# VectorE makes the low halves of more weight units, and makes them one turn later

### What is the reference?

```python
def rglru_mixer(u_x, u_gate, conv_w, conv_b, wa, ba, wx, bx, lam):
    xc = conv(u_x, conv_w) + conv_b                  # 4 taps, per channel
    r, ig = sigmoid(xc @ wa + ba), sigmoid(xc @ wx + bx)   # 8 blocks of 96 channels
    log_a = -8 * r * softplus(-lam)
    a, b = exp(log_a), sqrt(-expm1(2 * log_a)) * (ig * xc)
    h = scan(h -> a * h + b)                         # over the 512 tokens
    return h * gelu(u_gate)

for i in range(2):
    proj = rmsnorm(h, g[i]) @ w_in[i]                # w_in: units INA.. and INB..
    tok = rglru_mixer(...) if i == 0 else diff_attention(...)
    mo = memory_attention(q_mem, k_mem, v_mem)       # q_mem: units QMA, QMB
    h = h + concat(tok, mo) @ w_out[i]               # w_out: units OUTA.., OUTB..
    h = h + hier_moe(rmsnorm(h, g_ffn[i]), ...)      # top 2 of 16 experts
out = rmsnorm(h, final_g)
```

### Which lines change?

`low_by_dve` now also names units 10, 11 and 17 to 19. In the recurrence VectorE makes the low half of unit 5+c-1 in turn c (c from 1 to 7), where it made that of unit 5+c (c from 0 to 4). GpSimd no longer makes those of units 10, 11 and 17 to 19; VectorE makes the last three between its part of the experts and `overflow`. ScalarE makes the high half of unit 13 (OUTA+2) after the memory attention of layer 0, where it made it inside.

```diff
--- before.py
+++ after.py
@@ -65,7 +65,12 @@
 
 
 def low_by_dve(n):
-    return INA + RING <= n < QMA
+    return INA + RING <= n <= OUTA or INB <= n < INB + RING
+
+
+def dve_lows(n):
+
+    return sum(low_by_dve(k) for k in range(INA, n + 1))
 
 
 def pool_lows(n):
@@ -571,10 +576,6 @@
             for n in range(INA, INA + RING):
                 low(n)
             for c in range(RB):
-                if c == RB - 3:
-                    low(QMA)
-                if c == RB - 2:
-                    low(OUTA)
                 put_chunk(c)
             low(OUTA + 1)
             low_cat(0)
@@ -584,8 +585,6 @@
             up_low_part(0, 0)
             powers(2)
             expert_rows(0)
-            for n in range(INB, INB + RING):
-                low(n)
             overflow_rows(0)
             powers(3)
 
@@ -855,8 +854,6 @@
                         result(i - 2)
                     if 2 <= i < 2 + done:
                         high_cat(L, i - 2)
-                    if i == 2 + done and L == 0:
-                        high(OUTA + 2)
                 act.wait_ge(m_oev, MS + MS * L)
                 high_cat(L, done)
 
@@ -1008,6 +1005,7 @@
             recurrence()
             q_jobs()
             memory_attention(0)
+            high(OUTA + 2)
             high(OUTA + 3)
             up_high_part(0, 0)
             norm_ffn(0)
@@ -1095,6 +1093,12 @@
                 dve.wait_ge(up_high, 2 * e + 1 + 2 * NE * L)
                 dve.tensor_tensor(up_lo[e % SLOTS][0], up_raw[e % SLOTS][0], up_hi[e % SLOTS][0].bitcast(F32),
                                   ALU.subtract).then_inc(up_low[0], 1)
+
+            def low(n):
+
+                dve.wait_ge(unit_hi, split_before(n) + 1)
+                dve.tensor_tensor(part(ring_lo, n), part(ring, n), part(ring_hi, n).bitcast(F32), ALU.subtract
+                                  ).then_inc(unit_lo_dve, 1)
 
             def mean_square(n, t):
                 dve.wait_ge(n_sq, t + 1 + NORM_BASE[n])
@@ -1174,11 +1178,8 @@
                         conv(c)
                     if 1 <= c <= RB:
                         decay(c - 1)
-                    if INA + RING + c < QMA:
-                        n = INA + RING + c
-                        dve.wait_ge(unit_hi, split_before(n) + 1)
-                        dve.tensor_tensor(part(ring_lo, n), part(ring, n), part(ring_hi, n).bitcast(F32), ALU.subtract
-                                          ).then_inc(unit_lo_dve, 1)
+                    if 1 <= c and INA + RING + c - 1 <= OUTA:
+                        low(INA + RING + c - 1)
 
             def squares_of(b):
                 O = Osb[b % 2]
@@ -1453,6 +1454,8 @@
             norm_ffn(0)
             routing(0)
             experts_dve(0)
+            for n in range(INB, INB + RING):
+                low(n)
             overflow(0)
             norm(3, hnT, "mix1", lambda t: combine(0, t))
             diff_attention()
@@ -1491,7 +1494,7 @@
             def unit(n, k=KC):
 
                 if low_by_dve(n):
-                    pe.wait_ge(unit_lo_dve, n - INA - RING + 1)
+                    pe.wait_ge(unit_lo_dve, dve_lows(n))
                 else:
                     pe.wait_ge(unit_lo, pool_lows(n))
                 return [r[:, n % RING, :].rearrange("p (k n) -> p k n", k=k) for r in (ring_hi, ring_lo)]
```

### What does the profiler show before the change?

How to read it: one execution, slowest core, us unless ns; L and a number is a source line. 1 busy time by engine, 2 the same in 40 slices (tenths; PEclk the granted TensorE clock), 3 DMA queues, 4 the chain that set the end, 5 groups by cost and what they waited for, 6 DMA issues and landing times.

```text
span 999.9 us, 10377 instructions
## 1 busy us (share of the span) xinstructions
PE 833.0 (83%) x3928; PEld 605.3 (61%) x3928; DVE 452.6 (45%) x651; ACT 471.7 (47%) x694; POOL 417.9 (42%) x257
## 2 busy tenths in 40 slices
PE   4899996699779999994399999875899389999970
PEld 3666654478567667662277897553578267676740
DVE  1657788634525545331700002755624545554416
ACT  4436656732135666553412224875623146565621
POOL 2510022233035766655414332785341146767531
PEclk8999997799989999997599999976899689999995
DMA  7222225112548999957125322000011759999826
GB/s 284 85 85 91 76 84 186 49 64 85 211 157 301 340 373 356 362 204 301 57 74 213 109 100 77 9 1 1 22 43 56 267 194 341 354 371 361 312 89 241
DMA packets 35667, 174.58 MB, mean 175 GB/s; under 512 B 8320, under 2 KB 10016, under 8 KB 19360
## 3 DMA queue, kind: packets, MB, share of 16 engines
q1 hardware_dynamic: 23600, 152.10, 41.2%
q0 software_dynamic: 9984, 19.13, 5.4%
q10 hardware_dynamic: 2032, 2.67, 0.8%
HBM read 164.82 MB, written 24.25 MB: 189 GB/s over the span
## 4 chain that ended last, share of the span: by engine, by line
PE 61%; DVE 13%; ACT 9%; DMA 6%; POOL 5%; issue 5%; SPq 1%; DVEq 0%; POOLq 0%; ACTq 0%; PEldq 0%
PE ps L1512 28%; PE ps L1806 18%; PE ps L1707 7%; DMA ring<-in_units 4%; PE ps L1768 3%; POOL ring_low L493 2%; ACT ring_high L721 2%; DVE arena L1139 2%; DMA arena<-expert_rows 1%; DVE h L1390 1%; PE ps L1525 1%; ACT L797 1%; DVE arena L1166 1%; PE ps L1662 1%; POOL hnT_low L505 1%
## 5 line engine op out<-in xcount | busy, mean ns | idle before, releaser
L493 POOL TENSOR_TENSOR ring_low<-ring,ring_high 128x2048 fp32r<-128x2048 f32 (+1 forms) x22 | 97.3, 4428 | 120.9 <-ACT ring_high L721 96.5
L1512 PE MATMUL ps<-expw,memT 128*128 128x512 f32 x256 | 115.3, 593 | 0.6 <-ACT memT L947 0.6
L1512 PE MATMUL ps<-expw_low,ring_high 128*96 128x512 f32 (+1 forms) x256 | 105.6, 412 | 7.7 <-issue 3.7
L1512 PE MATMUL ps<-hnT_low,ring_high 128*96 128x512 f32 (+1 forms) x256 | 100.7, 393 | 0.0
L1512 PE MATMUL ps<-expw_low,ring_low 128*96 128x512 f32 (+1 forms) x256 | 100.7, 393 | 0.0
L721 ACT ACTIVATE ring_high<-ring 128x2048 fp32r<-128x2048 f32 (+1 forms) x27 | 48.1, 1785 | 80.7 <-DMA ring<-in_units 80.3
L1806 PE MATMUL ps<-ring_high,arena_low 128*128 128x512 f32 x240 | 81.9, 410 | 2.9 <-DVE arena_low L1316 2.9
L537 POOL TENSOR_TENSOR expw_low<-expw,arena_low 128x2048 fp32r<-128x2048 f32 x12 | 61.8, 5153 | 38.8 <-ACT arena_low L701 38.8
L1512 PEld LDWEIGHTS ps<-expw,memT 128*128 128x128 f32 x256 | 46.3, 190 | 47.4 <-issue 47.2
L1806 PE MATMUL ps<-expw_low,arena_low 128*128 128x512 f32 x176 | 71.4, 406 | 0.0
L1806 PE MATMUL ps<-arena_low 128*128 128x512 f32 x192 | 65.2, 412 | 4.7 <-DVE arena_low L1316 4.7
(11 more groups left out here) (258 smaller groups left out, 1899.4 us busy)
## 6 DMA issues: line engine op xcount, KB each, us to landing
expw<-in_experts SPq DMA_DIRECT2D x76, 1024.0 KB, 9.9
ring<-in_units SPq DMA_DIRECT2D x31, 1024.0 KB, 5.0
ring<-in_experts SPq DMA_DIRECT2D x20, 1024.0 KB, 8.0
arena<-expert_rows SPq DMA_DIRECT2D x16, 512.0 KB, 7.0
xs_rows<-arena SPq DMA_DIRECT2D x8, 512.0 KB, 11.9
h<-in_x SPq DMA_DIRECT2D x4, 512.0 KB, 10.2
out<-xs_all SPq DMA_DIRECT2D x4, 512.0 KB, 2.6
bias_rows<-hnT ACTq DMA_DIRECT2D x6, 192.0 KB, 6.1
```

The costliest lines, as they stand in the source:

```text
L493: pool.tensor_tensor(part(ring_lo, n), part(ring, n), part(ring_hi, n).bitcast(F32), ALU.subtract).then_inc(unit_lo, 1)
L1512: ins = mm(dst, lhsT, rhs, start=(k == 0), stop=(k == len(pairs) - 1))
```

### How long did it take before?

| what | value |
|---|---|
| median of three runs | 1000.45 us (997.8 to 1001.48) |
| profiled execution, its time and its span | 1001.62 us, 999.9 us |
| busy: PE, DVE, ACT, POOL | 833.0, 452.6, 471.7, 417.9 us |
| shares of the chain that ended last: PE, DVE, ACT, DMA, POOL | 61%, 13%, 9%, 6%, 5% |
| POOL `ring_low`, 22 operations | 97.3 us busy, 4428 ns each |
| ACT `ring_high`, 27 operations | 48.1 us busy, 1785 ns each |
| ACT `ring_high` of unit OUTA+2, inside the memory attention | starts at 194.03 us, 1.93 us |
| output projection starts (first L1707 of the chain) | 202.81 us |

### Did it help?

New time over old: 0.984, so faster.

The changed kernel takes 984.52 us (984.24 to 984.85, 4 runs) where the kernel before took 1000.97 us beside it (997.8 to 1001.79, 4 runs): a ratio of 0.984, 95% interval 0.982 to 0.986. Measured again on another occasion it took 985.34 us (983.25 to 985.87, 4 runs), a ratio of 0.984 (0.981 to 0.987). The profiled spans are 999.9 us before and 982.8 us after.

What follows compares the result with a forecast made beforehand. In the recurrence TensorE's 13.3 us a block was to set the pace instead of VectorE's 14.4 us turn. Savings of 9 + 1.5 + 5.9 = 16.4 us, less about 1 for friction, gave 985 us, range 980 to 991.

Steps and rivals of the forecast that it cites:

- The main cause: Recurrence: VectorE idles 3.5 us of each 14.4 us turn for the high half; one turn later these go.
- the 6.9 us convolution of two late turns: Recurrence, turns 5 and 6: convolution takes 6.9 us, usually 2.3, as VectorE stands still beside GpSimd's 4.6 us low half.
- The recurrence as a sum: Recurrence: block 7's gates come at about 149 us instead of 158.6; counted as 9 us saved.
- ScalarE's tail behind the last gates: End of the recurrence: ScalarE's tanh, square root and unit conversions behind block 7's gates don't shrink; 9 us counted.
- The conversion taken out of the memory attention: Memory attention: taking out the 1.9 us conversion gives about 1.5 us more; the output projection hides it later.
- Behind the experts: First combine: 7.2 us instead of 1.3 beside GpSimd's low halves; 5.9 us go unless the last expert's scatter is delayed.
- The friction: Whole kernel: about 1 us of new friction, taken off the 16.4 us of savings.
- The way to the other side: Chain stays on VectorE and ScalarE, no idle time recovered, five 2.3 us low halves added: about 1012 us; slower 0.02.

### Why was the prediction right, and where its terms were off?

**The total.** Forecast were 985 us in a range of 980 to 991; measured were 984.52 us against 1000.97, a ratio of 0.984 (0.982 to 0.986). Its terms were off by 0.7 to 2.4 us each, and these errors partly cancelled, so it is in part luck that the total fits so closely.

**The main cause: in the recurrence VectorE no longer waits for the half that it splits.** Before, VectorE reached the low half of a unit 3.5 us before ScalarE had made the high half, and stood there with the next scan and convolution behind it; a turn took 14.43 us. The wait closed a ring: behind the low half came VectorE's scan, convolution and decay terms, behind these ScalarE's tanh and square root, behind these ScalarE's next high half, and on that VectorE's next low half waited. The chain of the kernel before that ended last shows it, from ScalarE's square root on (start us, us, what):

```profile
103.89 0.63 ACT arena L797
104.52 1.39 ACT ring_high L721
...
106.00 0.10 DVE ring_low L1180
```

TensorE started the gate products of blocks 0 to 3 13.29 us apart all the same; VectorE fell 1.1 us a turn behind it, and this came out as TensorE's waits at blocks 6 and 7 (line, what it waited for, us in all, times, longest; first the kernel before, then that kernel with the lateness alone):

```profile
PE ps L1614 <- DVE arena L1139: 9.1, 2, 7.4
```

```profile
PE ps L1614 <- DVE arena L1139: 2.5, 1, 2.5
```

In the changed kernel this wait does not occur. One turn later the high half is long there (ScalarE ended one at 101.8 us, VectorE took it at 109.57), the ring is open, and the turn takes 13.36 us, which is TensorE's pace of 13.3 us for a block. With nothing but that lateness added to the kernel before, it took 993.94 us instead of 1000.86, and the memory queries were stored 7.25 us sooner. With nothing but the lateness taken out of the changed kernel it took 995.93 us against 999.28 before, and the recurrence was as long as before (113.1 us from the first gates to the queries, 112.8 before, 101.3 after). So about 7 of the 16.4 us come from the lateness alone, and 4 more in the recurrence only with its help.

**The second cause: GpSimd's low halves held VectorE.** The prediction said that the 6.9 us convolution of two late turns (it called them 5 and 6; they are 6 and 7) was 2.3 us of work beside a GpSimd operation. It is 2.31 us after. With units 10 and 11 given back to GpSimd, and all else as changed, the queries came 4.28 us later and the kernel took 989.28 us, against 984.5 to 985.3. Moving them without the lateness is worth nothing in the recurrence (113.07 us against 112.76): VectorE then waits 3.9 us for each of these high halves too and works 2.3 us on each, and its last convolution ends no sooner than with GpSimd beside it. This fits what the Trainium skill says on its page "SBUF — State Buffer", section "Who interferes with whom": a VectorE instruction with two SBUF inputs contends with a GpSimd instruction that reads SBUF, and the port pair that they share is an exclusive lock. The traces agree in kind: the stretched operation of block 6's convolution took 5.30 us from 136.78 on and ended 0.5 us after GpSimd's (136.89 + 4.64 us).

**The recurrence as a sum: 9 us forecast, 11.4 measured.** The step that missed was that ScalarE's tail behind the last gates does not shrink. The gates themselves were forecast at about 149 us and came at 148.83 (158.57 before). But from there to the stored queries it is 13.87 us instead of 15.88. In both kernels ScalarE still has the tanh and the square root of block 6 to do there. It began them 2.36 us behind the start of the last gates before (160.93) and 0.35 us after (149.18), because they need VectorE's decay terms of block 6, which come behind its convolution of block 7: before, the gates started right behind that convolution, and after, 3.4 us behind it. So ScalarE began block 7 4.95 us behind the start of the last gates before (163.52) and 2.94 us after (151.77). The delayed convolution had pushed both chains, and I had counted one.

**The conversion taken out of the memory attention: 1.5 us forecast, 2.4 measured for the stage.** ScalarE no longer makes the high half of unit 13 inside that stage. The stage took 28.36 us before and 25.92 after. With nothing but the conversion put back it took 27.39 us, 1.47 more. The other 1.0 us hangs on units 10 and 11: while these were GpSimd's, the stage took 28.36 us with the conversion inside (the lateness alone) and 25.93 us with it outside (the changed kernel with the two units given back). So the conversion was worth 2.4 us in the order of before, and the move of the two units saves 1.0 us only while the conversion is still inside; why is open. The gain of the stage is not shown in the whole kernel: with the conversion put back it took 985.71 us, not told apart from 984.5 to 985.3, and the key and value jobs that follow ran 1.5 us shorter in that trace, at a granted clock of 0.93 against 0.86 in the changed kernel's.

**Behind the experts: 5.9 us forecast, 5.2 measured.** VectorE made its three low halves while it waited for the rows, was ready 2.65 us before they landed, and the first combine fell from 7.24 to 1.29 us; the last scatter was not delayed (0.97 us). The missing 0.7 us are the second tile's rows, which had landed unnoticed during the long operation and are now waited for. With the three halves back on GpSimd the first combine took 7.33 us and the stretch was 5.23 us longer; the traced span rose by only 2.4 us of that (the median was 987.0 us), as TensorE's granted clock at the start of layer 1's experts was 0.93 in that trace and 0.80 in the changed kernel's.

**The friction, a reserve for new losses: about 1 us forecast, 2.3 measured** (1.6 up to the last scatter of layer 0, 0.7 behind layer 1's first projection). Of the 1.6 us, 1.5 were not a wait but TensorE's clock: they lie in the key and value jobs of layer 1's memory, where 16 matmuls took 5.36 us instead of 3.67, the granted clock being 0.69 over them and 1.00 (2.4 GHz) before. In the 17 us ahead of them TensorE was busy for 13.31 us at a granted clock of 1.00 in both kernels, so what it did there does not tell why. The 0.7 us were not taken apart. The added terms are 11.4 + 2.4 + 5.2 + 0.3 (the start) - 2.3 = 17.0 us (17.1 unrounded) for the spans; the medians differ by 16.4 us.

**The way to the other side did not come.** It had the chain stay on VectorE and ScalarE with five more low halves on top, 1012 us. VectorE's turn had room for them: it still idles 0.6 to 1.6 us before a convolution and about 1.2 us before the decay terms of a turn with a low half in it. With the lateness taken out of the changed kernel, though, the first half of that way is what happened: the turns stayed at 14.4 to 15.4 us.

### What carries over to other kernels?

On an engine that works in order, look at what stands behind a wait, not at how long the operation is: a piece of side work that is asked for one turn before its input is ready holds the whole loop, and the same piece one turn later cost nothing here. Check first that its consumer still has a turn to spare. Side work that VectorE and GpSimd could both do is better put on VectorE, in time that it idles anyway, when GpSimd's operation would fall beside VectorE operations on the critical path; but the two measures can depend on each other (here 7.25 us for the lateness alone, 0.3 us lost for the move alone, 11.4 us gained together), so measure each part both alone and undone before one is believed.

### What did the runs show of the hardware that was not expected?

A VectorE operation that runs into a row of GpSimd operations can wait for more than the one under way. In the kernel before, GpSimd made three low halves without a pause; the second ended at about 473.3 us and the third ran from there to 477.76, and VectorE's combine, which had started at 471.61, ended only at 478.85, 1.1 us after the third. With the three given back to GpSimd in the changed kernel it was the same: 451.12 + 13.41 = 464.53 us, and VectorE's operation ended at 465.63. The timeline of POOL in the kernel before, from the third operation on:

```profile
473.27 4.49 POOL L493 TENSOR_TENSOR ring_low<-ring,ring_high 128x2048 fp32r<-128x2048 f32 x1
```

An operation with a single tensor input was held as well: the `TENSOR_SCALAR` of 96x512 numbers took 4.46 us beside GpSimd's low half and 0.54 us otherwise.

TensorE's granted clock moves single stages by 1.0 to 2.4 us between kernels that differ only far away. The first 20 us of layer 1's experts ran at 0.80 before and after the change and at 0.93 with units 17 to 19 given back to GpSimd, 300 us ahead of them; the four key and value jobs of layer 1's memory took between 19.85 us (granted clock 0.93) and 22.22 us (0.79) in eight traces. A part worth 1.5 us, like the conversion here, can't be read off the total; it has to be read off its own stretch.
